# Pre-FFN norm ahead of the squared-ReLU layer: the running sum of squared tiles kept in PSUM

### What is the reference?

```python
x = x + rms_norm(merged @ w_out[l], post_mix_g[l])

hf = rms_norm(x, pre_ffn_g[l])          # needs sum(x * x) over the 1024 channels
u = jnp.square(jax.nn.relu(hf @ w_up[l])) @ w_down[l]
x = x + rms_norm(u, post_ffn_g[l])
```

### What was edited?

The first square is written to PSUM bank 4 instead of tile 8 of `work`. The first six of the seven adds read their running sum from bank 4 and write it back there, with the next square still read from SBUF; the seventh reads bank 4 and writes tile 8 of `work`, where the column sums read it as before. The number of instructions, their sizes, their order and their waits stay as they were.

```diff
-                    S.activation(w[:, FFN_SQUARES + t, :], xt(t), ACT.Square).then_inc(norm_act.sem, 1)
+                    S.activation(w[:, FFN_SQUARES + t, :] if t else bank(FFN_SUM), xt(t), ACT.Square
+                                 ).then_inc(norm_act.sem, 1)
...
-        FFN_SQUARES, FFN_FACTOR = 8, 44
+        FFN_SQUARES, FFN_FACTOR, FFN_SUM = 8, 44, 4
...
                     for t in range(1, KD):
                         dve.wait_ge(norm_act.sem, norm_act.at(t + 2))
-                        ins = V.tensor_tensor(w[:, FFN_SQUARES, :], w[:, FFN_SQUARES, :], w[:, FFN_SQUARES + t, :],
-                                              ALU.add)
+                        ins = V.tensor_tensor(bank(FFN_SUM) if t < KD - 1 else w[:, FFN_SQUARES, :], bank(FFN_SUM),
+                                              w[:, FFN_SQUARES + t, :], ALU.add)
                         if t < KD - 1:
                             dve_chain.link(dve, ins)
                     ins.then_inc(side_dve.sem, 1)
```

### Where does the old version spend its time?

The page is one execution under the profiler, slowest core; times in us unless marked ns, Lnnn a source line. Parts: engine busy times, 40 slices in busy tenths (PEclk is TensorE's granted clock), DMA queues, the critical chain, the costliest instruction groups (busy, mean ns, idle before and its releaser), DMA issues.

```text
span 2244.6 us, 30143 instructions
## 1 busy us (share of the span) xinstructions
PE 2172.0 (97%) x12632; PEld 1759.5 (78%) x12632; DVE 996.3 (44%) x1624; ACT 838.2 (37%) x1290; POOL 823.6 (37%) x366
## 2 busy tenths in 40 slices
PE   8999988999989999999998999999999899999997
PEld 6767778888878888877776878888887578888886
DVE  4232765535641022236336754443238775444323
ACT  4345521134442233243334354443234335444322
POOL 4423300024344444454232254444444234444442
PEclk9999987889999999999999999999999999999998
DMA  7222200014222322322111122223322122223321
GB/s 265 88 82 85 67 11 2 3 47 149 68 94 94 103 93 96 101 68 85 47 57 47 57 75 94 94 94 103 100 67 86 48 66 76 94 94 101 106 94 57
DMA packets 53008, 183.01 MB, mean 82 GB/s; under 512 B 5752, under 2 KB 5760, under 8 KB 52744
## 3 DMA queue, kind: packets, MB, share of 16 engines
q1 hardware_dynamic: 52872, 181.08, 24.3%
HBM read 176.32 MB, written 7.62 MB: 82 GB/s over the span
## 4 chain that ended last, share of the span: by engine, by line
PE 86%; DVE 9%; ACT 2%; DMA 1%; POOL 1%; issue 1%; SPq 0%; DVEq 0%; ACTq 0%
PE ps L322 20%; PE ps L323 20%; PE ps L324 20%; PE ps L1549 3%; PE ps L2558 2%; PE ps L2560 1%; PE ps L2559 1%; PE ps L1079 1%; PE ps L348 1%; DMA raw_units<-stream 1%; PE ps L342 1%; PE ps L343 1%; PE ps L1081 1%; PE ps L1080 1%; DVE work L1676 1%
## 5 line engine op out<-in xcount | busy, mean ns | idle before, releaser
L178 POOL TENSOR_TENSOR split_units<-raw_units,split_units 128x1024 fp32r<-128x1024 f32 x314 | 760.4, 2430 | 1355.4 <-ACT split_units L169 1355.3
L322 PE MATMUL ps<-x_split,split_units 128*128 128x512 f32 x1224 | 482.3, 394 | 9.8 <-POOL split_units L178 7.5
L323 PE MATMUL ps<-x_split,split_units 128*128 128x512 f32 x1224 | 477.8, 390 | 0.0
L324 PE MATMUL ps<-x_split,split_units 128*128 128x512 f32 x1224 | 477.4, 390 | 0.0
L169 ACT ACTIVATE split_units<-raw_units 128x1024 fp32r<-128x1024 f32 x314 | 329.9, 1052 | 375.3 <-PE ps L324 332.8
L322 PEld LDWEIGHTS ps<-x_split,split_units 128*128 128x128 f32 x1224 | 230.6, 188 | 64.5 <-issue 8.0
L323 PEld LDWEIGHTS ps<-x_split,split_units 128*128 128x128 f32 x1224 | 230.6, 188 | 48.6 <-issue 1.7
L324 PEld LDWEIGHTS ps<-x_split,split_units 128*128 128x128 f32 x1224 | 230.7, 188 | 48.2
L322 PE MATMUL ps<-hidden_split,split_units 128*128 128x512 f32 x608 | 237.4, 390 | 0.0
L324 PE MATMUL ps<-hidden_split,split_units 128*128 128x512 f32 x608 | 236.6, 389 | 0.0
L323 PE MATMUL ps<-hidden_split,split_units 128*128 128x512 f32 x608 | 236.6, 389 | 0.0
(11 more groups left out here) (462 smaller groups left out, 3289.8 us busy)
## 6 DMA issues: line engine op xcount, KB each, us to landing
raw_units<-stream SPq DMA_DIRECT2D x314, 512.0 KB, 3.7
bias_rows<-bias_line SPq DMA_DIRECT2D x1, 2816.0 KB
gate_rows<-work SPq DMA_DIRECT2D x10, 256.0 KB, 2.1
work<-gate_rows SPq DMA_DIRECT2D x10, 256.0 KB, 2.8
x<-x_t SPq DMA_DIRECT2D x4, 512.0 KB, 6.5
work<-bias_rows SPq DMA_DIRECT2D x1, 2048.0 KB
out_t<-x SPq DMA_DIRECT2D x8, 256.0 KB
vec<-vectors SPq DMA_DIRECT2D x1, 1159.5 KB, 8.9
```

Source lines behind the costliest of these rows:

```text
L178: gpsimd.tensor_tensor(self.split[:, u % SPLIT, 1, :], self.raw[:, u % RING, :], self.split[:, u % SPLIT, 0, :].bitcast(F32), ALU.subtract ...
L322: TE.matmul(out, high, rhs(0, k), start=(k == 0), stop=False)
L323: TE.matmul(out, high, rhs(1, k), start=False, stop=False)
L324: ins = TE.matmul(out, low, rhs(0, k), start=False, stop=last and shift is None)
```

### How long did it take before?

| | |
|---|---|
| median of 3 runs | 2249.46 us (2248.7 to 2250.14) |
| profiled execution, own time | 2246.5 us |
| its span | 2244.6 us |
| TensorE matmul busy | 2172.0 us (97%) |
| VectorE busy | 996.3 us (44%) |
| ScalarE busy | 838.2 us (37%) |
| GpSimd busy | 823.6 us (37%) |
| chain that ended last | PE 86%; DVE 9%; ACT 2%; DMA 1%; POOL 1%; issue 1% |

### Did it help?

New time over old: 0.9976, so close to no change.

The changed kernel takes 2243.67 us, the median of 19 runs (2241.27 to 2247.38), against 2249.27 us for the kernel before in the same session (19 runs, 2245.32 to 2256.35). The ratio is 0.9976 with an interval of 0.9969 to 0.9984: about 0.24% faster. A second session of 11 and 21 runs gave 0.9982 (0.9970 to 0.9994). Both kernels vary by some microseconds from execution to execution, so that one traced execution tells little by its total: the traced one after took 2244.76 us (span 2243.0 us), only 1.7 us less than the traced one before (2246.5 us).

The account below looks back on a forecast made before the run. TensorE was taken to bound the kernel, idling 2.44 us for the adds of squares near output tile 3. Removing that wait gave 2249.46 - 2.4 = 2247.0 us, with a range of 2245.0 to 2249.0 us.

Parts of the forecast that it names:

- TensorE no longer waits for the last of seven adds: Before the column sums near output tile 3: TensorE's 2.44 us idling, released by the last add of squares, goes away.
- Adds on PSUM at about 0.7 us each, the sum ready in 5.0 us: Seven adds of squares: no stretching with the sum in PSUM, ending near 618.6 us, ahead of TensorE's request at 622.5 us.
- Only the wait at its end lies on the path: 2.4 us: Chain of adds before the column sums: some 6 us shorter, but only TensorE's 2.4 us wait counts.
- The 0.8 us of matmuls between column sums and spread still cover the root and the reciprocal: After the column sums: 0.8 us of matmuls still hide square root and reciprocal, the norm's steps moving up together.
- No later wait takes the gain back, since the weights are prepared before TensorE wants them: After the norm: prepared weights let the 2.4 us gain last; GpSimd's subtractions may quicken, only the first being waited for.
- a lower clock only as the way to a slower kernel: After the earlier tile 3: engines and DMAs meet in new order, lower granted clock, about 2255 us; slower by over 0.2%: 0.02.
- the end of the sum: 2.4 us for the wait, and nothing for all else: Whole kernel: 2249.46 - 2.4 = 2247.0 us, with only TensorE's wait for the adds subtracted.

### Why was the prediction right in its mechanism and wrong in its time?

The prediction was 2247.0 us, with a range of 2245.0 to 2249.0 us and 0.92 for a change within 0.2%. Measured were 2243.67 us and 0.24% less, outside the range and just past that bound, though the interval (0.16% to 0.31%) and a second session (0.18% less) reach back over it.

**The main cause is the one that was forecast: TensorE no longer waits for the last of seven adds.** Before, the adds took 11.38 us because VectorE read both inputs from SBUF while GpSimd subtracted weight units; single adds were stretched from 0.68 us to 2.9 us, and TensorE stood still for 2.44 us before the column sums. With the running sum in PSUM the adds take 0.69 to 0.70 us each and 5.08 us in all, end before TensorE asks, and TensorE passes from output tile 3 to output tile 4 in 9.07 us instead of 11.81 us. That it was GpSimd beside VectorE, and not PSUM as such, was shown by leaving the sum in SBUF and holding back two of GpSimd's subtractions until the sum was done: 0.9982 of the kernel before. Both remedies together gave 0.9983, no more than one. And with the sum in PSUM but nine more adds behind it, the wait was 2.70 us again and the gain was gone (1.0022). The Trainium skill, page "SBUF — State Buffer", section "Who interferes with whom", says that a VectorE instruction with two SBUF inputs contends with a GpSimd instruction that reads SBUF, and that one with at most one SBUF input does not; the traces agree, with 2903 ns for the longest add before and 700 ns for the longest after, at the same place beside the same three subtractions.

**Adds on PSUM at about 0.7 us each, the sum ready in 5.0 us:** right, 5.08 us.

**"Only the wait at its end lies on the path: 2.4 us":** right in kind, a little short in size. All four traces of kernels without the wait gain 2.71 to 2.73 us in this stage. The 2.44 us of idling count from the end of a matmul, and matmuls overlap: from the start of the last one ahead of the wait to the column sums it was 2.83 us and is now 0.23 us, which is 2.60 us. Another 0.11 us is gained behind the column sums.

**"The 0.8 us of matmuls between column sums and spread still cover the root and the reciprocal":** they do cover them, but last longer. From the first of these matmuls to the spread are 1.47 us before (625.92 to 627.39 us) and 1.49 us after (624.86 to 626.35 us), and no wait stands before the spread in either.

**"No later wait takes the gain back, since the weights are prepared before TensorE wants them":** the first half is right, the reason isn't. TensorE does wait for weight units, 0.95 us at the start of output tile 3 and 1.95 us near 642 us, with and without the change. The second wait kept its length because GpSimd starts that unit sooner too: the start of its subtraction near 641 us moved up by 2.7 us with TensorE's start of output tile 4. But time is given back by the clock. In all four traces without the wait TensorE's granted clock falls to the lower level (1.2 GHz) for some 3.3 us (in one trace from 642.84 to 646.15 us), beginning about a microsecond after the 1.95 us wait, and costs 1.6 us; in four of five traces of the kernel before the same wait, just as long, is followed by full clock. The prediction had a lower clock only as the way to a slower kernel. Why the fall comes more often without the wait for the sum, no run shows.

**The step that failed is the end of the sum: 2.4 us for the wait, and nothing for all else, TensorE's clock included.** The median fell by 5.6 us. Over all sessions the mean of 30 runs of the changed kernel is 2244.7 us and that of 70 runs of the kernel before 2249.4 us, a difference of 4.7 us, so that some of the 5.6 us is likely the luck of one session. Every run's span and mean granted clock split such a difference, as an estimate. The 53 runs of the three kernels without the wait (the changed one, the one with GpSimd held back, and both together) take 3.1 us less at full clock (95% interval 2.4 to 3.8 us) than 51 runs of the kernel before; with the noise that is the 2.7 us of the traces. They also lose 1.6 us less to the lower clock (0.4 to 2.8 us). So the term for the wait was small by 0.3 us or a little more, and the term left at nothing was some 1.6 us. The saving lies in the clock elsewhere in the program, as near 642 us the clock costs more without the wait than with it. For the changed kernel alone the clock's part is 1.4 us with an interval from -0.1 to 2.9 us: likely, but not shown by itself. Why the clock falls less elsewhere stays open: behind the stage the program is the same in both, yet takes up to 5 us more or less from one execution to the next, with stretches of lower clock that come and go. That the gain comes from PSUM itself is ruled out by the kernel with the sum in SBUF, which was as fast.

**The range** had only three runs of the kernel before to go by, within 1.4 us of each other. Nineteen runs of it spread over 11 us. Three runs said too little about the spread, and 2 us on either side was too narrow.

### What carries over to other kernels?

A VectorE operation with both inputs in SBUF that is several times longer than its equals is worth a look at GpSimd's timeline beside it; one input in a free PSUM bank, or GpSimd's work moved behind it by a wait, cured it here, and one of the two was enough. The cure is worth what the waiting engine gets back between two fixed points of its program, here 2.7 us of a chain made 6.3 us shorter. In a kernel whose executions differ by some microseconds, set the range by that spread, take several traces of each side before a difference far from the change is explained, and split the times of all runs by their granted clock.

### What did the runs show of the hardware that was not expected?

- Adds with two SBUF inputs and subtractions on GpSimd hold each other up: three GpSimd subtractions took 7.96 us beside adds on SBUF and 7.09 us beside adds on PSUM, and a single subtraction beside the adds was enough to stretch one add to 2900 ns.
- A short wait can be followed by a lower clock or not. The same wait for a weight unit near 642 us (1.93 to 1.98 us in all these traces) was followed by a stretch at the lower level in all four traces that reach it 2.7 us sooner, and in one of five of the kernel before; each time it cost 1.6 us.
- Stretches of lower clock between 1205 and 1262 us appear in one trace of the kernel before (granted clock 0.94 on average there) and in the one with nine more adds (0.92); the two lost 5.1 and 5.2 us between 1209 and 1308 us, with no program line changed there.
- 20 float32 products of 128x128 are 40 matmuls in the trace and took 4.5 us of TensorE, about 0.11 us for each matmul.
